# Sparse attention of two request groups: three phases per layer against one phase of interleaved slots

**Profile.** One profiled execution on the slowest core, in us unless ns is written; L12 is line 12 of the kernel. 1 busy time (PEld: TensorE's weight loads), 2 busy tenths in 40 slices (PEclk: granted clock), 3 DMA queues, 4 the chain that ended last, 5 costly groups with the idle time before them and its releaser, 6 DMA issues. The chain is left out here.

```text
span 3081.7 us, 43424 instructions
## 1 busy us (share of the span) xinstructions
PE 2596.3 (84%) x16870; PEld 2301.8 (75%) x16870; DVE 1597.5 (52%) x2550; ACT 1029.5 (33%) x1842; POOL 174.4 (6%) x144
## 2 busy tenths in 40 slices
PE   6997778999692878787999874779998997678999
PEld 6886546999672878536999774569997886546999
DVE  3343633655537644276655455456564343634655
ACT  3221523543342111104543531135434212523543
POOL 0000001001000000002001013010010000002011
PEclk9798878999896988558999886679998797889999
DMA  5531463555220000003554420235543541373553
GB/s 209 180 104 57 163 216 123 165 164 158 89 90 16 1 1 1 31 23 110 165 164 145 130 75 1 89 121 166 164 156 123 169 132 65 127 245 113 167 164 98
DMA packets 109826, 360.58 MB, mean 117 GB/s; under 512 B 12868, under 2 KB 14788, under 8 KB 106180
## 3 DMA queue, kind: packets, MB, share of 16 engines
q1 hardware_dynamic: 107332, 353.79, 35.5%
q10 hardware_dynamic: 2304, 4.20, 0.4%
HBM read 345.97 MB, written 28.61 MB: 122 GB/s over the span
## 5 line engine op out<-in xcount | busy, mean ns | idle before, releaser
L610 DVE TENSOR_TENSOR parts<-ring,parts 128x1024 fp32r<-128x1024 f32 x320 | 407.2, 1275 | 333.2 <-ACT parts L538 333.1
L538 ACT ACTIVATE parts<-ring 128x1024 fp32r<-128x1024 f32 x320 | 338.6, 1061 | 519.1 <-PE bank L491 499.6
L489 PE MATMUL bank<-hidden_high,parts 128*128 128x288 f32 x1280 | 380.6, 297 | 0.0
L489 PE MATMUL bank<-uh,parts 128*128 128x288 f32 x1280 | 379.7, 297 | 0.0
L490 PE MATMUL bank<-hidden_low,parts 128*128 128x288 f32 x1280 | 377.7, 295 | 0.0
L490 PE MATMUL bank<-ul,parts 128*128 128x288 f32 x1280 | 377.7, 295 | 0.0
L491 PE MATMUL bank<-hidden_high,parts 128*128 128x288 f32 x1280 | 376.4, 294 | 0.0
L491 PE MATMUL bank<-uh,parts 128*128 128x288 f32 x1280 | 376.4, 294 | 0.0
L491 PEld LDWEIGHTS bank<-uh,parts 128*128 128x128 f32 x1280 | 241.1, 188 | 0.0
L491 PEld LDWEIGHTS bank<-hidden_high,parts 128*128 128x128 f32 x1280 | 241.1, 188 | 0.0
L490 PEld LDWEIGHTS bank<-hidden_low,parts 128*128 128x128 f32 x1280 | 240.2, 188 | 0.4
(11 more groups left out here) (476 smaller groups left out, 4644.8 us busy)
## 6 DMA issues: line engine op xcount, KB each, us to landing
ring<-in_wts SPq DMA_DIRECT2D x430, 512.0 KB, 4.7
xp<-in_cmp SPq DMA_DIRECT2D x112, 256.0 KB, 3.0
raw<-in_slc SPq DMA_DIRECT2D x64, 256.0 KB, 3.5
shared<-in_slc SPq DMA_DIRECT2D x64, 256.0 KB, 3.5
out_win_out<-in_win SPq DMA_DIRECT2D x16, 1016.0 KB
raw<-in_winT SPq DMA_DIRECT2D x8, 1024.0 KB, 6.2
shared<-in_winT SPq DMA_DIRECT2D x8, 1024.0 KB, 6.2
w<-in_w SPq DMA_DIRECT2D x2, 2048.0 KB, 9.4
```

Of the source, the lines that this page charges most:

```text
L489: pe.matmul(out, wh, src_h(k), start=(start and k == 0), stop=False)
L538: act.activation(parts[:, t % NHIGH, 0, :], quarter(t), ACT.Copy).then_inc(s["high_made"], 1)
L610: dve.tensor_tensor(parts[:, t % NHIGH, 1, :], quarter(t), parts[:, t % NHIGH, 0, :].bitcast(F32), ALU.subtract).then_inc(s["split"], 1)
```

**Old kernel.**

| | us |
|---|---|
| three timed runs | 3077.18, 3082.84, 3085.81 (median 3082.84) |
| the profiled execution | 3083.54 |
| its span, first to last instruction | 3081.7 |
| mean granted TensorE clock | 0.867 of full speed |
| layer 0: compression ends, preparation 274.0 to 296.3 | 22.3 |
| layer 0: prompt attention 296.3 to 394.8 | 98.5 |
| layer 0: decode attention 394.8 to 503.7 | 108.9 |
| layer 3: the same three, 2578.0 to 2805.9 | 227.9 |

**Computes.**

```
q, kc, vc, ks, vs, kw, vw, gate = split(u @ w_in)      # 16 query heads, 4 key/value heads of 64
q = rmsnorm(q); ks, kw = rope(rmsnorm(.))              # rope also on q for two branches
kcmp, vcmp = compress(every 32 rows of kc, vc: gelu(x @ w1) @ w2)   # 1024 past rows from pages
for each head:
  o_cmp = softmax(q . kcmp) vcmp                       # one score per 32-row block
  pick the 16 best 64-row blocks by the o_cmp weights  # decode has 17 blocks: one is dropped
  o_slc = softmax(rope(q) . ks[picked]) vs[picked]
  o_win = softmax(rope(q) . kw[last 512]) vw
  o = g0 * o_cmp + g1 * o_slc + g2 * o_win
y = o @ w_out
```

**Modification.**

- `w1` goes to the ring: key weights in slot 0, value weights in slot 1, behind the last projection quarters. The channel stage's first two slabs are loaded at the end of attention instead, the second of them only after the last decode products.
- Transposes of values and gates, `qb`, `qbr` and `knew` move into the compression phase, at slots 26, 34, 42, 50 and 66 (VectorE's part at slot 60).
- Pages lie in ten areas of 1 MB: six in `raw` (the former `xp`), four in the ring. Groups of a pair: 2 windows, then 4 of four pages. Group G goes to area G mod 10. Four groups load during the compression; those from 10 on wait for the products of an earlier pair.
- The rest of the preparation, prompt and decode become one phase with slots x = 2 to 19. Job x takes its scores and exponentials in slot x and its transposes and values in slot x+2; pair b of decode begins in slot 2 + 4b and is spread over 6 slots.
- In a job: the causal mask is added by a matmul into the bank (`identr`, `causalr`, one-pass float32), maximum and exponentials read the bank, the mask's move to SBUF is gone; scores have one pair of banks, so job n waits for the exponentials of n-1. The multiply goes to GpSimd. Transposes share one bank, in two steps for the second chunk. Products alternate between the halves of the array. Both compressed heads are done once, before the slots.
- In decode: the products go over pages first and sequences second.

The diff, cut to its core:

```diff
+GROUPS, HERE = 6, 6
+AREAS = HERE + 2 * SLAB // (4 * 4 * P)
+def area_free(G):
+    return (G - AREAS) // GROUPS + 1 if G >= AREAS else 0
 # projection, SyncE
-                    load_quarter(ch, sp, first + t // 4 + 2, t % 4)
+                    if t < 16: load_quarter(ch, sp, first + t // 4 + 2, t % 4)
+                    else:      load_w1(sp, 0, t - 16)
+                for j in range(1, 4): load_w1(sp, 1, j)
                 sp.wait_ge(s["gates_split"], 1)
-                load_slab(ch, sp, first + 7)
+                load_w1(sp, 1, 0)
 # compression, SyncE
+                sp.wait_ge(s["made"], UNITS - 2)
+                for G in range(4): load_group(ch, sp, n_, raw, pt, G)
 # attention, SyncE
+                for G in range(4, 10): load_group(...)
...                (24 transfers of the window output)
+                for G in range(10, GROUPS * DB // 2):
+                    if area_free(G) > area_free(G - 1): sp.wait_ge(s["d_pv"], area_free(G))
+                    load_group(ch, sp, n_, raw, pt, G)
+                load_slab(ch, sp, first + 6)
+                sp.wait_ge(s["d_pv"], DB // 2)
+                load_slab(ch, sp, first + 7)
 # attention, TensorE: the order of a slot
+                for x in range(2, LAST + 1):
+                    if x - 2 < NJ: turn(x - 2, 0)
+                    first_half(x)     # k=2, 3: transposes 0, 2; k=4: page products; k=0: compressed scores; k=5: o
+                    if x - 2 < NJ and JOBS[x - 2][0]: turn(x - 2, 1)
+                    if x < NJ: scores(x)
+                    second_half(x)    # k=0: window scores; k=1: page scores; k=2, 3: transposes 1, 3; window products
+                    if x - 2 < NJ: values(x - 2)
+                def scores(n):
+                    if n: pe.wait_ge(s["exp_done"], 4 * n)
+                    for hh in range(2): pe.matmul(ch.bank[hh]..., identr[:, :], causalr[:, :, :], start=True, stop=False)
+                    for br in range(2):
+                        for hh, pp in heads: mm = pe.matmul(ch.bank[hh]..., qr[pp, t, ...], kv[pp, 4 + 4 * br + t // 4, 0:K], start=False, stop=True)
 # ScalarE: copy(x-2,0), decode copies 0/2, decode out, copy(x-2,1), exp(x), decode exponentials, decode copies 1/3, out
 # GpSimd, once per job
+                    pool.wait_ge(s["factored"], n + 1)
+                    pool.tensor_tensor(pr[:, j, :, 0:K], pr[:, j, :, 0:K], hst[:, j, 3, :]...broadcast, ALU.mult).then_inc(s["scaled"], 1)
 # VectorE: the order of a slot
+                    if 3 <= x <= NJ: factor(x - 1)
+                    first_half(x)     # k=0, 1: compressed softmax; k=3: factors
+                    if x < NJ: shift(x)
+                    second_half(x)    # k=4: combination; k=0: window scores; k=1: choice and page scores
```

More of the change, by code:

```diff
@@ new lines, in _ @@
+                exp(1)
+                act.wait_ge(s["cs_shift"], 1)
+                act.activation(sc, sc, ACT.Exp, scale=SCALE).then_inc(s["cs_exp"], 1)
+                for x in range(2, LAST + 1):
+                    if x - 2 < NJ:
+                        copy(x - 2, 0)
+                    for k, j in ((2, 0), (3, 2)):
+                        bp = begin(x, k)
+                        if bp is not None:
+                            decode_copy(bp, j)
+                    bp = begin(x, 5)
+                    if bp is not None:
+                        decode_out(bp)
+                    if x - 2 < NJ and JOBS[x - 2][0]:
+                        copy(x - 2, 1)
+                    if x < NJ:
+                        exp(x)
+                    if x == 2:
+                        act.wait_ge(s["pct_t"], 1)
+                        act.activation(pcT.rearrange("p a t -> p (a t)"), ch.bank[5][:, 0:2 * P], ACT.Copy).then_inc(s["pct_c"], 1)
+                    bp = begin(x, 0)
+                    if bp is not None:
+                        decode_exp(bp, 0, pcs, 1)
+                        decode_exp(bp, 2, pw, 2)
+                    bp = begin(x, 1)
+                    if bp is not None:
+                        decode_exp(bp, 1, ps, 3)
+                    for k, j in ((2, 1), (3, 3)):
+                        bp = begin(x, k)
+                        if bp is not None:
+                            decode_copy(bp, j)
+                    if 0 <= x - 2 < NJ and (x - 2) % 4 == 3:
+                        out(x - 2)
@@ new lines, in _ @@
+                step(ins, s["vb_done"])
+                dve.wait_ge(s["cs_exp"], 1)
+                step(dve.tensor_reduce(st[:, 1, :].unsqueeze(2), flat, AX.X, ALU.add))
+                step(dve.reciprocal(st[:, 2, :], st[:, 1, :]))
+                half = st[:, 2, :].rearrange("p (c h) -> p c h", c=NCH)
+                step(dve.tensor_tensor(half, half, gt[:, 0:NCH, 0:NH], ALU.mult))
+                for c in range(NCH):
+                    step(dve.tensor_tensor(sc[:, c, :, :], sc[:, c, :, :], ch.c(f"cmpok{c}").unsqueeze(1).broadcast_to((P, NH, NCP)), ALU.mult))
@@ L2462 @@
+                step(dve.tensor_tensor(pc.rearrange("p c (h b) -> p (c h) b", h=NH), flat, wide(2), ALU.mult), s["pc_done"])
+                for x in range(2, LAST + 1):
+                    if 3 <= x <= NJ:
+                        factor(x - 1)
+                    first_half(x)
+                    if x < NJ:
+                        shift(x)
+                    second_half(x)
 MIXERS = [nsa_mixer, rwkv_mixer, hgrn_mixer]
```

878 lines of the change are left out of this document (462 added, 416 removed).

**Estimate beforehand.** No engine was full in the three phases behind the compression: two chains left gaps. Slots 129.8, head 22, clock 12, pages 3, ends 2 make 168.8 us against 228.8; less 5.5 elsewhere, 109 over both layers off 3083.5: 2974, own range 2952 to 2998.

**After the run.** Faster: a run takes 3.7% less time than it did.

The changed kernel takes 2969.57 us (median of 4 runs, 2964.83 to 2970.94) against 3082.61 (4 runs, 3077.18 to 3085.81) for the kernel before: ratio 0.963, 95% interval 0.9615 to 0.965. The forecast was 2974, its own range 2952 to 2998. The profiled execution has a span of 2968.9, 112.8 less than before.

The account below looks back on a forecast made before the run.

Parts of the forecast that it names:

- Slots: New merged phase: each slot lasts its job's chain plus the decode step sharing it; 129.8 us per layer in all.
- Clock: TensorE work in the slots' paths, some 45 us, at granted clock 0.8: 12 us more per layer, bounds 0 and 45.
- Head: Start of the merged phase: root, reciprocal, both compressed heads, softmax rest, first two jobs between; 22 us per layer.
- Pages: Groups 10 and 11, loadable only after pair 0's products in slot 6, come late in slot 7: 3 us, bounds 0 and 36.
- Rival C: Merged phase: pages come late three times, 33 us more a layer, 3040 us in all; chance 0.07.
- Rival D: Merged phase: prompt and decode streams hardly overlap, in-order waits stall each other; 24 us a layer slower, 3131; chance 0.05.
- Rival E: Page products and job values: half arrays don't run side by side; 20 us a layer more, 3014; chance 0.11.
- GpSimd: A job's multiply, moved from VectorE, has a slot to itself: 0 us on the path.
- Rival A: Slots: VectorE and GpSimd hold each other up, one multiply lost per slot; 29 us a layer, 3032; chance 0.10.
- the forecast's signs of failure: Merged phase: wrong if slots are even, every pair waits for pages, or VectorE's small operations last over 1 us.
- rival B: Merged phase: denser TensorE keeps full clock and mask products cost nothing; gains 12 + 3 + 3, 2938; chance 0.17.
- Elsewhere: Outside the merged phase: compression 2.5 us longer, channel stage's start 3 later, `w1` and pages zero; 5.5 per layer.

Follow-up runs that it names:

- experiment 4: Changed kernel with page areas given free, and the two following weight slabs loaded, at the window products instead of the page products: 2947.1 us, ratio 0.9572.
- experiment 11: Changed kernel with decode slots put behind the prompt's, and page areas and weight slabs released at the window products: 3052.9 us, ratio 0.9919.
- experiment 8: Kernel before, with only its decode page and window products alternating between the two sequences: 3062.4 us, ratio 0.9936.
- experiment 1: Changed kernel with decode slots numbered from 18 instead of 2, so decode runs behind the prompt without interleaving: 3092.3 us, ratio 1.0033.
- experiment 2: Changed kernel with page, window and prompt value products issued one array half after the other, as in the kernel before: 2993.5 us, ratio 0.9715.
- experiment 3: Changed kernel with the probabilities' multiply by the gate factors back on VectorE, none on GpSimd: 2971.2 us, ratio 0.9634.
- Experiment 7: Changed kernel without the two causal mask products per job, its output lacking the mask: 2969.6 us, ratio 0.9637.
- experiment 10: Changed kernel with page areas given free at the window products, the last weight slab still waiting for the last page products: 2958.9 us, ratio 0.9603.

**Why the prediction was right.**

The mechanism was right: two chains with gaps, one laid in the other's. That the size came out so near (2969.6 for 2974) was in part luck: two errors of 7 to 8 us a layer cancel. The forecast's terms against layer 0's 168.5 us:

- **Slots.** Read at ScalarE's last instruction of each slot, the first eight last 56.1 us: 5.6, 7.8, 2.9, 5.2, 11.6, 13.0, 3.5, 6.5. Forecast 52.0, and 3 for pages; the page wait of 4.3 is in the slot of 13.0, so 51.8 without it. Slots 10 to 13: 12.8, 11.3, 8.3, 7.4 = 39.8 for 39.2; 14 and 15: 24.3 for 24.0; 16 and 17: 9.1 for 7.0; tail 8.1 for 7.6. The rule "a slot is the chain of its job plus the decode step that shares its engine" holds to 3% in the sum (133.1 without the page wait for 129.8); single slots are off by up to 1.1 us either way, and slots 16 and 17 by 2.1 together. As signs to look for, "13 to 14 between reductions in slots 10 and 14" was careless: by ends these slots take 12.8 and 13.0, but between reductions the time is spread over three of them (11.3 into slot 10, 11.5 into 14).
- **Clock: mis-sized.** Slots with pages and clock were forecast at 144.8 and are 137.4. The forecast took 12 us for a granted clock of 0.8 in the slots, the level of the old phases; it is 0.89 there, and beyond the sums at full clock and the page wait the slots show only 3.3. The step that failed is that interleaving would leave the clock as it was: by experiments 4 and 11 the same instructions run at 0.90 with it and 0.80 without. The whole phase reads 0.83 because the head is at 0.50.
- **Head: mis-sized.** 22 us forecast, 29.9 measured (276.0 to 305.9). The small products were set at 3.5 us, the full-clock price (3.80 in experiment 4); they took 6.84, and the other products of the head were at half clock too. The forecast had put the clock's whole cost on the slots and none on the head. A second term was too small. Up to the root the forecast had 5.4 us and it took 5.7, but the reciprocal starts 3.7 later, behind the first job's reductions (shown above); of its 22 us the forecast had left 1.9 for the first two jobs. The reciprocal's own 3.45 was right, and of the 4.7 idle microseconds that stood before it, 2.7 are still there, ahead of those reductions. No experiment turned this order round.
- **Pages.** Once, in slot 7, 4.3 us for 3. Experiment 4 removed it. Rival C (late three times) has fallen.
- **Overlap.** 60.0 of gain per layer were forecast in the phases; 61.2 were measured in layer 0 and 58.7 in layer 3. Experiment 11 against 4 shows that interleaving carries 53 a layer, experiment 8 that the product order carries 10 even in the old phases. What the other parts do by themselves (preparation moved, ten areas, no phase ends) wasn't tried alone; by experiment 1, with decode behind the prompt, all parts together don't pay for the page waits and the single banks that come with them, and by experiment 11, with the page waits mostly gone, they bring 25 us in both layers, little more than the product order. Rival D (hardly any overlap) has fallen.
- **Half arrays side by side.** 3.4 us for 32 instructions at full clock; 3.67 measured. Rival E has fallen by experiment 2; its price, 20 a layer in the forecast, is 12.
- **GpSimd.** Rival A's 29 us a layer have fallen: with the multiply back on VectorE the time is the same (experiment 3). But one of the forecast's signs of failure did show: two of VectorE's small operations last over 1 us, to 1.78. The forecast called that a proof against it; it was too strong. Its zero was too low all the same. Of the eight stretched operations in layer 0 four have slack behind them; behind the other four the job's reductions start at once, with their scores already there (at 357.59 in the rows above, where the scores end at 356.7). They start 0.5 to 0.9 us later for it, 2.7 in all at most: an estimate from the trace's rows, where the ends of the products are modelled. Experiment 3 can't show it, since VectorE's own multiply then stands in the same places. L2484 and L2478 end with GpSimd's multiply to within 0.04 us, while a pair of reductions that reads a bank (351.50 to 352.92, beside a multiply from 351.33 to 352.37) keeps its 1.42. By the rule in the Trainium skill ("SBUF — State Buffer", section "Who interferes with whom"), that GpSimd and a VectorE operation which needs the shared port pair exclude each other for a whole instruction, this is what has to be seen, and the trace agrees.
- **Mask products (rival B).** The forecast counted 3 us for them, B nothing. Experiment 7 finds no time gained when they go, but at a lower clock, and 1.5 us a layer gained in the head, so B isn't shown there. B's other half, full clock in the phase, has failed (0.83), though its direction was right for the slots (0.89, from 0.77 and 0.80).
- **Elsewhere.** Compression +2.0 for 2.5. `pT` 5.0 us after its issue for "5 to 6"; the two stretches behind the NSA layers show +1.3 and +2.0 for 3. The weights in the ring cost nothing. 5.5 a layer were forecast, about 3.7 paid.

**What to carry to other kernels.**

Two dependent chains that each leave their engines half idle are worth interleaving, and the gain can be summed beforehand, slot by slot, from the durations in the old trace. When buffers are handed back to a loader, hand each one back at its own last reader: one semaphore for all of them cost 14 us here, and a second one, counted behind the window products, won them back. Where two engines' streams are merged, look at what stands first in each in-order stream: here a reciprocal that was ready to run stood 3.7 us behind another chain's step. And on a phase where the granted clock moves between its levels, an edit of under about 10 us can't be judged from one median: look at the clock of the stretch first.

**What the runs showed of the hardware.**

- Fewer TensorE instructions did not shorten layer 0's slots: without the mask products their granted clock was 0.83 instead of 0.89, and they took 143.1 us instead of 138.6.
- The same instructions ran at a granted clock of 0.90 with decode and prompt interleaved and 0.80 one behind the other (109.3 and 129.1 us of TensorE's time).
- Kernels that differ by a few TensorE instructions in one place had layer 0's head 5 us apart (23.7 and 28.8), by whether part of it ran at full clock (the small products took 3.80 or 6.84 us). Executions of one kernel lie up to 11 and 16 us apart (experiment 10: 2948.0 to 2959.4, experiment 3: 2957.7 to 2973.9); that the clock makes those too is not shown, since one execution of each is traced.
- Two half-array products side by side start every 0.21 us as a pair, in a row about every 0.19 one by one: alternating them makes 3.6 us of 6.2 for 32 instructions.
- A 128x2 operation on VectorE took 1.75 us with GpSimd's 1024-column multiply under way, ending with it, and 0.16 without it; a reduction out of a bank was not held.
